# An MoE layer's last gather moved to pass 15, a transposed selection in another PSUM bank, and three 2 MB loads in halves

## The chip, the cores and the metric

The kernel runs on one core of a Trainium2 chip. The metric is the device time of one execution in microseconds. Five engines work beside each other and meet at semaphores: PE (matrix), DVE (vector), ACT (scalar), POOL, and SP, which here only issues the DMAs of the weight stream. SBUF is the on-chip memory, and PSUM with its eight banks takes the results of PE. An f32 matmul of the program is two PE instructions in the trace.

## The reference

One decoder layer on 264 tokens (256 of a prompt, 8 of a sample group): a mixer (gated linear attention and a gated MLP), then a mixture of 32 experts of which each token uses 4, then a gated embedding and a final norm. The change lies in the mixture:

```python
def moe(x, w_router, b_router, w_gate, b_gate, w_up, b_up, w_down, b_down):
    logits = (x @ w_router + b_router).astype(jnp.float32)
    top_v, top_i = lax.top_k(logits, TOP_K)
    wts = jax.nn.softmax(top_v, axis=-1)
...
    def expert_block(args):
        xblk, eid = args
        g = xblk @ w_gate[eid] + b_gate[eid]
        u = xblk @ w_up[eid] + b_up[eid]
        g = jnp.minimum(g, SWIGLU_LIMIT)
        u = jnp.clip(u, -SWIGLU_LIMIT, SWIGLU_LIMIT)
        hmid = (u + 1.0) * (g * jax.nn.sigmoid(SWIGLU_ALPHA * g))
        return hmid @ w_down[eid] + b_down[eid]
```

All is f32. The weights of the experts are 32 x 3 x 4 MB, read once.

## The kernel before

The first 275 us compute the mixer and the router. Then 32 passes (q = 0 to 31) follow, one for each expert. An expert's weights come in six chunks of 2 MB (two each of gate, up and down) into a ring of 8 slots. Chunk m of the whole stream goes to slot m % 8, and SP may issue its load only when chunk m - 8 has been used: the wait is `chunk_used >= m - 7`, a semaphore that PE raises at a chunk's last matmul. The first eight chunks (0 to 7) are loaded beside the mixer, wherever its buffers come free; chunks 8 to 11 are the first that wait for a used chunk (L535's twin at L487), the rest follow in loops (L535), and the last expert's six chunks are loaded as halves of 1 MB each (L550).

A pass takes up to 64 tokens (CAP). In it PE multiplies the gathered tokens `xe` with the gate chunks, then with the up chunks (L917; 8 matmuls, so 16 instructions, for each chunk), ACT copies the rows out of PSUM (L2148), PE turns them (L925), DVE adds the biases and makes the activation (L1691 to L1709), and PE multiplies the result `gs` with the two down chunks (L917). ACT copies the output rows (L2158).

Passes come in pairs. The pass with `half` 1 (16, 18, ... 30 in the second part) also gathers the tokens of the next two experts into both halves of `xe`: 8 matmuls of 32 rows (L935) and 16 of 128 rows (L942), against the 0/1 matrix `Ssel` that DVE has made (L1644). They stand between the last up chunk and the first down chunk, half of them ahead of the turning of the up rows and half behind it. The pass with `half` 0 (2, 4, ... 12, 17, 19, ... 31) adds the outputs of the two experts before it back to the hidden state: PE multiplies them with the turned weight matrix `SWT` (L962, eight results in the banks of `SCATTER = ((0, 4), (5, 6), (7, 2), (1, 0))`), DVE adds each result to `hT` (L1727, semaphore `main.added`), and `turn_selection` (L950) turns the next weights matrix `Swt` into SELECT_BANK, which is bank 7. Bank 7 is the fifth of the eight that DVE adds. DVE makes four of the additions ahead of the activation's last steps (L1691, L1708, L1709) and four behind them.

Pass 14 (WIDE) takes 128 tokens of the expert with the most tokens, so its matmuls have twice the length (L994). Pass 15 has `half` 0, pass 16 computes six more tiles of the embedding's projection (L865). Pass 31 is written out as `last_pass` (L1116, L1104): it works by half chunks, and DVE makes its activation in two halves (L1718 to L1720), so that PE starts the first down chunk after the first of them. Behind it stand the last additions (L983), the gate of the embedding (L1234, from the two 2 MB chunks of `w_ple_gate` loaded at L568), and the norm.

The order on each engine is the order in which the code is written. Loops of four passes (two on DVE for a part) carry passes 2 to 13 and 17 to 28; the others are written out.

## Time and profile before

| | us |
|---|---|
| median of three runs | 1250.92 (1250.82 to 1251.45) |
| profiled execution, its own time | 1249.45 |
| span of its instructions | 1247.7 |
| PE busy | 1205.3 |
| DVE busy | 369.1 |
| ACT busy | 235.3 |
| bytes moved | 455.81 MB, mean 365 GB/s |

### The profile page before, as it was taken

Reading aid. Unit: us, or ns where it says so; the run is one execution under the profiler, and the core shown is the slowest. Engines: PE = TensorE matmul, PEld = TensorE weight load, DVE = VectorE, ACT = ScalarE, POOL = GpSimd, SP = SyncE. Lnnn points to the kernel's source line nnn. Section 1 sums busy time; section 2 is a strip of 40 time slices with the busy share of each in tenths; the row PEclk is TensorE's granted clock in tenths of the full one; section 3 lists DMA queues with packets and bytes.
Section 4 is the critical chain, followed back from the end, with each engine's and each line's share of the span. In section 5 each row is a group of like instructions: output and inputs, shape, how many; then the busy total and the mean of one; then the engine's idle time right before and its main releaser. Section 6 shows DMA issues by size and latency. Waiting matters only on the chain.

```text
span 1247.7 us, 15591 instructions
## 1 busy us (share of the span) xinstructions
PE 1205.3 (97%) x6082; PEld 652.3 (52%) x6082; DVE 369.1 (30%) x984; ACT 235.3 (19%) x454; POOL 22.2 (2%) x60
## 2 busy tenths in 40 slices
PE   8999999999999999999999999999999999999998
PEld 6887888884434344343334544443434434343456
DVE  3427743235221222212121321212122221212136
ACT  2424431123111111111111111111111111111133
POOL 2001100010000000000000000000000000000000
PEclk9999999999999999999999999999999999999999
DMA  9735658558999999999999999999999999999980
GB/s 302 246 123 179 229 178 327 177 223 330 427 427 428 428 428 429 429 429 429 428 429 429 428 424 427 399 428 427 427 428 429 428 429 429 429 429 428 422 318 35
DMA packets 72938, 455.81 MB, mean 365 GB/s; under 512 B 7350, under 2 KB 42340, under 8 KB 47548
## 3 DMA queue, kind: packets, MB, share of 16 engines
q1 hardware_dynamic: 66464, 443.83, 86.5%
q0 software_dynamic: 2736, 9.08, 2.0%
q10 hardware_dynamic: 3692, 2.28, 0.7%
q8 instruction: 31, 0.51, 0.2%
q14 instruction: 15, 0.12, 0.0%
HBM read 449.33 MB, written 5.83 MB: 365 GB/s over the span
## 4 chain that ended last, share of the span: by engine, by line
PE 80%; DMA 14%; DVE 4%; issue 1%; ACT 1%; DVEq 0%; ACTq 0%; SPq 0%
PE bank L917 41%; PE bank L679 17%; DMA ring<-in_w_up_dram 14%; PE bank L942 5%; PE bank L994 3%; PE bank L1234 2%; PE bank L925 2%; PE bank L1116 2%; PE bank L935 2%; PE bank L962 1%; DVE regC L1691 1%; PE bank L865 1%; PE bank L950 0%; DVE hT L1727 0%; PE bank L721 0%
## 5 line engine op out<-in xcount | busy, mean ns | idle before, releaser
L917 PE MATMUL bank<-ring,regC 128*64 128x512 f32 x2880 | 634.8, 595 | 16.6 <-DMA ring<-in_w_up_dram 14.6
L917 PEld LDWEIGHTS bank<-ring,regC 128*64 128x64 f32 x2880 | 199.8, 137 | 404.9 <-issue 371.0
L1691 DVE TENSOR_TENSOR regC<-bank,biasT 128x512 f32<-128x512 f32 x61 | 42.2, 692 | 578.0 <-PE bank L925 576.6
L679 PE MATMUL bank<-regA,ring 128*128 128x264 f32 x832 | 189.5, 386 | 0.0
L679 PEld LDWEIGHTS bank<-regA,ring 128*128 128x128 f32 x832 | 156.3, 190 | 26.6 <-issue 0.8
L2148 ACT ACTIVATE regD<-bank 128x512 f32<-128x512 f32 x62 | 37.0, 597 | 236.9 <-PE bank L917 228.2
L1727 DVE TENSOR_TENSOR hT<-hT,bank 128x264 f32<-128x264 f32 x144 | 56.7, 426 | 78.3 <-PE bank L962 25.3
L2158 ACT ACTIVATE regD<-bank 64x512 f32<-64x512 f32 x60 | 35.5, 592 | 192.2 <-PE bank L917 191.9
L942 PE MATMUL bank<-regC,regB 128*128 128x128 f32 x544 | 69.2, 281 | 0.0
L942 PEld LDWEIGHTS bank<-regC,regB 128*128 128x128 f32 x544 | 63.1, 191 | 3.9
L962 PE MATMUL bank<-regE,regD 128*128 128x264 f32 x224 | 55.9, 393 | 0.0
L2152 ACT ACTIVATE regC<-regC 128x512 f32<-128x512 f32 x31 | 19.5, 630 | 158.6 <-DVE regC L1697 158.6
L962 PEld LDWEIGHTS bank<-regE,regD 128*128 128x128 f32 x224 | 40.3, 190 | 16.8 <-issue 11.4
L994 PE MATMUL bank<-ring,regC 128*128 128x512 f32 x96 | 41.9, 594 | 0.0
L925 PEld LDWEIGHTS bank<-ident,regD 128*128 128x128 f32 x248 | 28.1, 141 | 26.2 <-issue 24.3
L925 PE MATMUL bank<-ident,regD 128*128 128x128 f32 x248 | 38.9, 280 | 0.0
L2138 ACT ACTIVATE regC<-bank 128x512 f32<-128x512 f32 x33 | 18.0, 594 | 84.4 <-PE bank L942 77.9
L994 PEld LDWEIGHTS bank<-ring,regC 128*128 128x128 f32 x96 | 18.0, 190 | 22.4 <-issue 22.3
L679 PE MATMUL bank<-regD,ring 128*128 128x264 f32 x128 | 28.9, 387 | 0.0
L1234 PE MATMUL bank<-regA,ring 128*128 128x264 f32 x128 | 28.9, 387 | 0.0
L1234 PEld LDWEIGHTS bank<-regA,ring 128*128 128x128 f32 x128 | 24.2, 190 | 4.5 <-issue 0.4
L679 PEld LDWEIGHTS bank<-regD,ring 128*128 128x128 f32 x128 | 24.2, 190 | 4.5 <-issue 0.4
(354 smaller groups left out, 687.0 us busy)
## 6 DMA issues: line engine op xcount, KB each, us to landing
ring<-in_w_up_dram SPq DMA_DIRECT2D x62, 2048.0 KB, 24.7
ring<-in_w_down_dram SPq DMA_DIRECT2D x62, 2048.0 KB, 26.1
ring<-in_w_gate_dram SPq DMA_DIRECT2D x62, 2048.0 KB, 21.7
ring<-in_w_in_dram SPq DMA_DIRECT2D x28, 1024.0 KB, 6.7
out_dram<-ring POOLq DMA_DIRECT2D x9, 512.0 KB, 5.9
ring<-in_state_gla_dram POOLq DMA_DIRECT2D x8, 512.0 KB, 4.9
ring<-in_w_o_dram SPq DMA_DIRECT2D x4, 1024.0 KB, 7.7
ring<-in_w_gate_dram SPq DMA_DIRECT2D x4, 1024.0 KB, 30.6
```

The costliest lines, as they stand in the source:

```text
L679: ins = mm(zbank((kind, f))[:, 0:T], front[s][:, k, half * P:(half + 1) * P], rhs[:, k, :], start=(k == 0), stop=(k == KT - 1))
L917: ins = mm(bank[b][n * CAP:(n + 1) * CAP, :], lhs(k + i), by_k[s][:, i, n * 512:(n + 1) * 512], start=(k + i == 0), stop=(k + i == KT - 1))
L925: ins = turn(bank[b][:, j * P:(j + 1) * P], rows_sb[:, which, j * P:(j + 1) * P], ident[:, :])
L935: mm(out[i][j], x2_smp[r, j * P:(j + 1) * P], Ssel[r, NB, places], start=(j == blocks[0]), stop=False, skip_group_check=True)
L942: ins = mm(out[i][j], x2[:, b, f * P:(f + 1) * P], Ssel[:, b, places], start=False, stop=(b == NB - 1), skip_group_check=True)
L962: mm(bank[SCATTER[j][i]][:, 0:T], y_rows[:, i, j * P:(j + 1) * P], SWT[0], start=True, stop=True)\
L994: ins = mm(bank[banks[n]][:, :], lhs[:, k + i, :], by_k[s][:, i, n * 512:(n + 1) * 512], start=(k + i == 0), stop=(k + i == KT - 1))
L1234: ins = mm(bank[GATE_BANKS[f % 4]][:, 0:T], by_col[s][:, kf, (f % HALF) * P:(f % HALF + 1) * P], n3T[:, kf, :], start=(k == 0), stop=(k == ...
L1691: return v.tensor_tensor(out, v_in, bias.to_broadcast([P, HALF, 2, CAP]), ALU.add)
L1727: v.tensor_tensor(hTv[:, f, :], hTv[:, f, :], bank[banks[j][i]][:, 0:T], ALU.add)\
L2148: a(by_tile(rows_sb[:, which, :]), by_row(bank[b][:, :]), ACT.Copy).then_inc(ps.rows_ready, 1)
L2158: ins = a(y_rows[half * CAP:(half + 1) * CAP, i, :], bank[DOWN_ROWS][i * CAP:(i + 1) * CAP, :], ACT.Copy)
```

## The change

Three things are done.

1. **Last gather.** The gather for expert 31 leaves pass 30 and is made in pass 15 (`LAST_AT`), behind `turn_selection`, for 64 places only, into `xe_last`, a part of `regB` that is free. DVE makes its `Ssel` at the start of pass 15 (`select_last`), waits at the end of the pass for the new semaphore `last_gathered` and then makes the `Ssel` of passes 17 and 18; ACT copies the result out of banks 5 and 6 ahead of its copy of `SWT`. Pass 30 has no gather left, and DVE makes its activation in two halves as in the last pass (`up_halves_step`, the former `last_up_step`); PE waits for each half.
2. **Bank.** `turn_selection` writes bank 5 in place of 7 in passes 2, 4, ... 12 and 17, 19, ... 29. It then waits for three additions of DVE, not for five.
3. **Halves.** Chunks 8, 9 and 10 are loaded as two halves of 1 MB. The first waits for `half_used`, raised by PE in the middle of chunks 0, 1 and 2, the second for `chunk_used` as before.

Apart from these, semaphores are merged (`ld_w00` into `ld_router`, `h_sum` and `rms_sum` into `norm_sum`), and the rarely run extra passes gather for themselves.

```diff
@@
+        xe_last = view(regB, NB * D + D // 2, KT, CAP)
@@
+        IN_HALVES = 3
+
         def expert_loads(m):
 
-            return 16 * (m // SLOTS + 1)
+            return 16 * (m // SLOTS + 1 + (m >= SLOTS and m % SLOTS < IN_HALVES))
@@
+        LAST_AT = WIDE + 1
+
+        def select_bank(q):
+
+            return GATHER_BANK if pair_of(q)[1] == 0 and q not in (0, LAST_AT, E - 1) else SELECT_BANK
@@
-            for m in range(SLOTS, early * PER_EXPERT):
+            for m in range(SLOTS, SLOTS + IN_HALVES):
+                for ks, used in ((slice(0, 2), half_used), (slice(2, HALF), chunk_used)):
+                    sp.wait_ge(used, m - SLOTS + 1)
+                    sp.dma_start(by_k[m % SLOTS][:, ks, :], chunk_source(ROT + m // PER_EXPERT, m % PER_EXPERT)[:, ks, :])\
+                        .then_inc(slot_loaded[m % SLOTS], 16)
+            for m in range(SLOTS + IN_HALVES, early * PER_EXPERT):
                 sp.wait_ge(chunk_used, m - SLOTS + 1)
                 load(m)
@@
+                        if first_half and i == 1:
+                            ins.then_inc(half_used, 1)
                     ins.then_inc(ps.used, 1)
@@
                     pe.wait_ge(main.selected, j + 2)
-                    pe.wait_ge(main.added, added + 5)
-                    turn_selection(main)
+                    pe.wait_ge(main.added, added + (3 if select_bank(q) == GATHER_BANK else 5))
+                    turn_selection(main, select_bank(q))
+                    if q == LAST_AT:
+                        gather(slice(0, CAP))[1].then_inc(last_gathered, 1)
                     pe.wait_ge(main.mid_ready, j + 1)
                     pe.wait_ge(main.added, added + 2)
                     weights_step(main, DOWN_ROWS, down, chunks(4, 6))
+                elif q == E - 2:
+                    turn_rows(main, 2 * j + 2, 1, UP_TURNED)
+                    pe.sem_inc(main.gathered, 1)
+                    for half in range(2):
+                        pe.wait_ge(main.mid_ready, j + 1 + half)
+                        weights_step(main, DOWN_ROWS, down, chunks(4 + half, 5 + half))
                 else:
-                    pe.wait_ge(main.selected, j + 1)
+                    pe.wait_ge(main.selected, j + (2 if q == LAST_AT + 1 else 1))
                     gather(blocks=range(HALF // 2))
@@
-                tokens = lambda k: xe[:, k, own]
+                tokens = lambda k: xe_last[:, k, :]
@@
+            def select_last():
+
+                for b in range(NB + 1):
+                    ins = v.tensor_scalar(Ssel[:, b, 0:CAP], iota_c[:, 0:CAP], rankv[:, b, E - 1:E], None, ALU.is_equal)
+                return ins
@@
-                        if q + 2 == WIDE:
+                        if q == LAST_AT:
+                            ins = select_last()
+                        elif q + 2 == WIDE:
                             ins = select_tokens_wide()
-                        elif q < E - 1:
+                        elif q + 2 < E - 1:
                             ins = select_pair(j + 2)
@@
-                    if q < E - 1:
+                    if q < E - 2:
                         up_step(main, j, bass.ds(j, 1))
                     else:
-                        last_up_step(j, bass.ds(j, 1))
+                        up_halves_step(j, bass.ds(j, 1))
@@
+                if q == LAST_AT:
+                    dve.wait_ge(last_gathered, 1)
+                    select_pair(j + 2)
@@
+                if q == LAST_AT:
+                    act.wait_ge(last_gathered, 1)
+                    for i in range(2):
+                        a(xe_last[:, i * HALF:(i + 1) * HALF, :],
+                          bank[GATHER_BANK + i][:, 0:HALF * CAP].rearrange("p (f c) -> p f c", f=HALF), ACT.Copy)
```

On PE, at the end of pass 15, this stands before (`regE,regD` is an addition's matmul, `ident,regA` the turning of the weights, `ring,regC` the first down chunk):

```order
L962 MATMUL bank7<-regE,regD 128x264 [waits main_g_ready]
L962 MATMUL bank2<-regE,regD 128x264
L962 MATMUL bank1<-regE,regD 128x264 [waits main_added,main_rows_ready]
L962 MATMUL bank0<-regE,regD 128x264
L950 MATMUL bank7<-ident,regA 128x128 [waits main_added,main_selected]
L950 MATMUL bank7<-ident,regA 128x128
L950 MATMUL bank7<-ident,regA 128x8
L917 MATMUL bank4<-ring,regC 64x512 [waits slot_loaded6,main_added,main_mid_ready]
```

and this in the changed kernel, at the same place (`regC,regB` is the gather; seven more rows of its 32-row part read like the first two):

```order
L967 MATMUL bank7<-ident,regA 128x128 [waits main_added,main_selected]
L967 MATMUL bank7<-ident,regA 128x128
L967 MATMUL bank7<-ident,regA 128x8
L952 MATMUL bank5<-regC,regB 128x64
L952 MATMUL bank6<-regC,regB 128x64
...
L959 MATMUL bank5<-regC,regB 128x64 x8
L959 MATMUL bank6<-regC,regB 128x64 x8
L932 MATMUL bank4<-ring,regC 64x512 [waits slot_loaded6,main_added,main_mid_ready]
```

The whole gather of 24 matmuls stands between the turning and the first down chunk. On PE in pass 30, from the last up chunk to the first down chunk, this stands before:

```order
L917 MATMUL bank1<-ring,regC 64x512 [waits slot_loaded7]
L917 MATMUL bank1<-ring,regC 64x512 x7
L935 MATMUL bank5<-regC,regB 128x128 [waits main_selected]
...
L942 MATMUL bank5<-regC,regB 128x128 x4
L942 MATMUL bank6<-regC,regB 128x128 x4
L925 MATMUL bank3<-ident,regD 128x128 [waits main_rows_ready]
L925 MATMUL bank3<-ident,regD 128x128 x3
L935 MATMUL bank5<-regC,regB 128x128
...
L942 MATMUL bank6<-regC,regB 128x128 x4
L917 MATMUL bank4<-ring,regC 64x512 [waits slot_loaded0,main_mid_ready]
```

and this in the changed kernel:

```order
L932 MATMUL bank1<-ring,regC 64x512 [waits slot_loaded7]
L932 MATMUL bank1<-ring,regC 64x512 x7
L942 MATMUL bank3<-ident,regD 128x128 [waits main_rows_ready]
L942 MATMUL bank3<-ident,regD 128x128 x3
L932 MATMUL bank4<-ring,regC 64x512 [waits slot_loaded0,main_mid_ready]
L932 MATMUL bank4<-ring,regC 64x512 x7
L932 MATMUL bank4<-ring,regC 64x512 [waits slot_loaded1,main_mid_ready]
```

Only the turning of the up rows is left between the two, and the second down chunk waits for DVE's second half. On SP, from chunk 7 on, the loads stand like this before:

```order
L487 DMA ring<-in_w_gate_dram 128x4096 [waits z_done]
L487 DMA ring<-in_w_up_dram 128x4096 [waits pw_done]
L487 DMA ring<-in_w_up_dram 128x4096 [waits chunk_used] x2
L487 DMA ring<-in_w_down_dram 128x4096 [waits chunk_used] x2
L539 UNCONDITIONAL_BRANCH [waits order_ready]
```

and like this in the changed kernel:

```order
L497 DMA ring<-in_w_up_dram 128x4096 [waits pw_done]
L541 DMA ring<-in_w_up_dram 128x2048 [waits half_used]
L541 DMA ring<-in_w_up_dram 128x2048 [waits chunk_used]
L541 DMA ring<-in_w_up_dram 128x2048 [waits half_used]
L541 DMA ring<-in_w_up_dram 128x2048 [waits chunk_used]
L541 DMA ring<-in_w_down_dram 128x2048 [waits half_used]
L541 DMA ring<-in_w_down_dram 128x2048 [waits chunk_used]
L497 DMA ring<-in_w_down_dram 128x4096 [waits chunk_used]
```

Three DMAs have become six, each first half ahead of the wait for the whole chunk.

## Rows read from the trace of the kernel before

**Rows 1.** The page: GB/s that the DMA engines moved, in 40 slices of 31.2 us.

```profile
GB/s 302 246 123 179 229 178 327 177 223 330 427 427 428 428 428 429 429 429 429 428 429 429 428 424 427 399 428 427 427 428 429 428 429 429 429 429 428 422 318 35
```

**Rows 2.** Chain of waits, passes 10 to 30: start us, us, what released the next.

```profile
565.75 33.63 DMA ring<-in_w_up_dram
...
748.18 13.88 PE bank L917 x64
762.07 5.54 PE bank L865 x24
...
781.05 17.32 PE bank L917 x80
...
1125.40 35.49 DMA ring<-in_w_up_dram
```

**Rows 3.** Windows, pass 16: PE, PEld, DVE, ACT, POOL busy, clock, DMA share, GB/s.

```profile
784.00:786.00 2.00, 2.00 (x12) 0.72 (x10) 0.00 (x0) 0.00 (x0) 0.00 (x0) 1.00 0.68 180
786.00:788.00 2.00, 2.00 (x12) 0.68 (x10) 0.00 (x0) 0.00 (x0) 0.00 (x0) 1.00 0.65 213
...
790.00:800.00 10.00, 10.00 (x50) 3.49 (x48) 0.87 (x2) 0.60 (x1) 0.00 (x0) 1.00 1.00 429
```

**Rows 4.** SP's timeline in pass 16: start us, us, issues of 2 MB loads.

```profile
771.23 4.50 SPq L535 DMA_DIRECT2D ring<-in_w_down_dram  x2
784.82 3.75 SPq L535 DMA_DIRECT2D ring<-in_w_gate_dram  x2
```

**Rows 5.** DMA issues of 784.8 to 784.9 us: KB, us to landing.

```profile
ring<-in_w_gate_dram SPq DMA_DIRECT2D x1, 2048.0 KB, 7.8
```

**Rows 6.** Timeline of PE: six short matmuls; a full gather, in pass 14.

```profile
281.29 0.83 PE L903 MATMUL bank<-regC,ones 128*128 128x32 f32 x6
281.96 0.92 PE L865 MATMUL bank<-pT,ring 128*128 128x264 f32 x3
...
708.95 1.16 PE L935 MATMUL bank<-regC,regB 32*128 32x128 f32 x16
710.04 3.84 PE L942 MATMUL bank<-regC,regB 128*128 128x128 f32 x32
713.72 0.54 PE L950 MATMUL bank<-ident,regA 128*128 128x128 f32 x3
```

**Rows 7.** Chain of waits, chunks 0 to 2 on PE.

```profile
288.28 10.45 PE bank L917 x48
```

**Rows 8.** Windows at the stream's opening, columns as in rows 3.

```profile
290.00:292.00 2.00, 2.00 (x12) 0.70 (x10) 1.10 (x8) 0.00 (x0) 0.00 (x0) 1.00 0.06 20
292.00:294.00 2.00, 2.00 (x12) 0.72 (x10) 1.64 (x10) 0.00 (x0) 0.00 (x0) 1.00 0.60 131
```

**Rows 9.** The stretch of the last expert's half chunks, columns as in rows 3.

```profile
1170.00:1198.60 28.60, 27.23 (x128) 10.90 (x128) 5.74 (x13) 4.37 (x8) 0.00 (x0) 1.00 1.01 420
```

**Rows 10.** Timeline of PE at the end of pass 2.

```profile
361.77 0.59 PE L950 MATMUL bank<-ident,regA 128*128 128x128 f32 x3 [0.64 <-DVE hT L1727]
```

**Rows 11.** Timeline of passes 30 and 31 and of the gate behind them.

```profile
1160.94 3.65 PE L917 MATMUL bank<-ring,regC 128*64 128x512 f32 x16 [0.65 <-DMA ring<-in_w_up_dram]
...
1164.64 0.60 ACT L2148 ACTIVATE regD<-bank 128x512 f32<-128x512 f32 x1 [2.50 <-PE bank L917]
...
1170.21 7.09 PE L917 MATMUL bank<-ring,regC 128*64 128x512 f32 x32
...
1177.13 19.19 SPq L568 DMA_DIRECT2D ring<-in_w_ple_gate_dram  x2
...
1196.48 0.60 PE L925 MATMUL bank<-ident,regD 128*128 128x128 f32 x4
...
1198.45 7.09 PE L1116 MATMUL bank<-ring,regC 128*64 128x512 f32 x32 [1.38 <-DVE regC L1720]
...
1208.35 9.14 PE L1234 MATMUL bank<-regA,ring 128*128 128x264 f32 x40
```

**Rows 12.** DMA issues of 1177.1 to 1177.3 us, columns as in rows 5.

```profile
ring<-in_w_ple_gate_dram SPq DMA_DIRECT2D x1, 2048.0 KB, 29.0
```

More of the change, by code:

```diff
@@ L1094, in last_pass @@
             def last_pass(chunks):
-                j, half, added = E - 1, pair_of(E - 1)[1], returns(E - 1)
-                own = slice(half * CAP, (half + 1) * CAP)
-                tokens = lambda k: xe[:, k, own]
+                j, added = E - 1, returns(E - 1)
+                tokens = lambda k: xe_last[:, k, :]
                 def back(n):
@@ L1212, in _ @@
                 pe.wait_ge(main.selected, E + 2)
+                gather(EXTRA_PLACE)
                 turn_selection(main)
@@ L2131, in _, with gathered_out @@
                 pw_out(f)
-            def gathered_out(ps, item, turned, halves, places=slice(0, P)):
+            def gathered_out(ps, item, turned, halves, places=slice(0, P), weights_bank=SELECT_BANK):
                 act.wait_ge(ps.gathered, item + (2 if ps is main else 1))
```

65 lines of the change are left out of this document (35 added, 30 removed).

## The prediction

> **What bounds the kernel now.** I read the rate of the DMA engines over the span first, then the chain of waits, then windows and SP's timeline at the one place where the rate falls. From the eleventh slice on (312 us) it stands at 427 to 429 GB/s until slice 37, with one visible dip, 399 in slice 26 [rows 1]. The other slices read 422 or more. So the weights of the experts run as one stream at the queue's full rate, and the end of that stream can only move with three things: when it starts, how long it runs dry, and what follows its last bytes.
>
> The chain of waits says the same from the other side. In passes 10 and 29 its pieces are loads of 33.6 and 35.5 us [rows 2], so PE waits for the queue there; around pass 14 the pieces are PE's own. A 2 MB chunk takes 2.097 MB / 428.5 GB/s = 4.9 us and a pass of six 29.4 us.
>
> The dip is the place to understand. From 748.18 us PE goes through without a wait: the down chunks of pass 15, the projection tiles (5.54 us), the up chunks and gather of pass 16, and then its first down chunk at 781.05 [rows 2]. SP issued the last load before that in the piece that ends at 775.7, and the next one only at 784.82 [rows 4], when this first down chunk (the first fifth of the piece of 17.32 us) was used. The queue ran dry meanwhile: 180 and 213 GB/s in two windows of 2 us, 429 afterwards [rows 3], so 2 x (1 - 180/428.5) + 2 x (1 - 213/428.5) = 2.2 us of it are lost. The load issued at 784.82 lands after 7.8 us [rows 5], of which 4.9 are its bytes and 2.9 the cost of an empty queue. From here to pass 31 the queue never runs dry again. Hence the stream's end hangs on PE's work between pass 13, where PE still waits for the queue, and this down chunk, microsecond for microsecond.
>
> **Part 1, gather added in pass 15.** This is in exactly that stretch, with nothing beside it: PE turns the weights, makes the gather, then starts the down chunk, and it had no pause there that a gather of this length could fill. The gather of 128 places in pass 14 runs from 708.95 to the next instruction at 713.72, 4.8 us [rows 6]. The new one has the same 48 instructions at half the length, 64 columns. Does that make it cheaper? Six instructions of only 32 columns with 128x128 weights start (281.96 - 281.29) / 6 = 0.112 us apart [rows 6]; the full gather's 32 of that kind take 3.7 us or 0.115 each. So the length does not set the spacing, and the floor is 8 pairs of 32-row ones (two rows of weights side by side) and 32 others, 40 x 0.112 = 4.5 us. I take **+4.8**, with 4.5 and 5.0 as ends. Behind it SP's issue at 784.82, the six issues before it in passes 15 and 16, ACT's copy of the weights and DVE's next selection move as well. The issue in the middle of pass 15 will find an empty queue too, but that is a part of the same 4.8 us: the later issue decides. DVE's second selection has the whole gate step of pass 16 as cover; without it PE's gather in pass 16 would wait about 1 us.
>
> The Trainium skill, "TensorE: Matmul & The Clock Gate", Back-to-back issue gap, gives a stream of short matmuls a spacing of about 81 ns; by it the gather would take an estimated 40 x 0.081 = 3.2 us and the sum would be 1.6 us lower. The same page's section LDWEIGHTS says the load takes its number of columns / 1.2 in ns, 107 for 128 columns, whatever the matmul's length. The 0.112 of the row above agrees with this and not with the 81.
>
> **Part 2, gather removed in pass 30.** The last up chunk of pass 30 waits for its load (1160.94) and ends at 1164.59; with the gather, PE starts the down chunk at 1170.21 [rows 11]. Without it ACT's copy ends at 1165.24, and from the turning to the first down chunk pass 31 shows what the halved activation needs: 1196.48 to 1198.45, 1.97 us. So the down chunk starts at 1165.24 + 0.05 + 1.97 = 1167.26, which is 2.95 earlier. From there to 1208.35 PE's order has no pause but such small ones, so the rest moves along, less some 0.15 at half chunks that now land just behind PE: 2.8. But the gate's first matmul (L1234) needs the first chunk of `w_ple_gate`, and this was issued at 1177.13 and took 29.0 us [rows 11, 12]: it lands at 1206.1, and 1208.35 - 2.8 = 1205.55 is too early. The queue is full then, so no issue makes it land sooner. What remains is 1208.35 - 1206.15 = **-2.2**. The second chunk comes behind it in time for the fifth tile. Ends: -1.5, if the half chunks hold PE up more, and -2.4.
>
> **Part 3, halves.** Chunk 8 is issued when chunk 0 is used, 3.5 us after PE's start (48 instructions take 10.45 us [rows 7]). The queue is empty by then: 20 GB/s in 290 to 292, 131 in 292 to 294 [rows 8]. Its first half can start 8 instructions sooner, 8 x 10.45 / 48 = 1.7 us, and the second half's issue comes before the first has passed (2.4 us for 1 MB). From there the queue is full. Halves move a little slower: 420 GB/s where the last expert's stand, against 429 [rows 9, 1], 2% of three chunks or 0.3 us. I take **-1.5**, ends -1.8 and 0 (if the start is lost again at the next refill, where SP waits for the down chunk of pass 0). The gain lives through passes 1 to 13, because PE ends them waiting for the queue, and shifts all of the stretch above.
>
> **Part 4, bank.** In pass 2 PE waits 0.64 us for DVE at the turning and then turns 0.6 us; with the turning done earlier it could start the down chunk some 1 us sooner in each pass of that kind [rows 10]. Passes 2 to 12 end in a wait for the queue, which was dry nowhere between; passes 17 to 29 lie behind the last dry spot and end in such a wait too; pass 15, the only one in the stretch that counts, keeps bank 7. The gain is 0; it only deepens the reserve. It would be worth its 1 us if pass 15 had it. The merged semaphores wait for small loads of the first 30 us: 0.
>
> **Sum.** +4.8 - 2.2 - 1.5 = +1.1 us. The profiled execution took 1249.45, so the changed one 1250.6; the median of three lies 1.5 higher, and the same step from there is 1250.9 + 1.1 = **1252.0 us**.
>
> **Rivals.**
> - *The opening gain is lost* (slower). The refill in pass 0 is a second place where PE decides. If the queue runs dry there because it is 1.5 us further on, the halves give nothing, and the sum is +4.8 - 2.2 = +2.6, with the half chunks' 0.3 up to +2.9: 1253.7. It decides from the point where the load issued in pass 0's down part finds less than 2.9 us of work in the queue. The full rate from slice 11 on speaks against it. 0.18.
> - *The dry spot is not PE's* (faster). If something else holds the queue at 785, the gather hides in PE's reserve, and -2.2 - 1.5 = -3.7 remain: 1247.2. That SP's issue stands right behind the down chunk speaks against it. 0.09.
> - *The short gather costs half.* If spacing went with the 64 columns, 40 x 0.056 = 2.2 us, the sum is -1.5: 1249.4. The row of 32 columns speaks against it; the skill's 81 ns would put it between. 0.08.
>
> **How the numbers follow.** The forecast has 0.60, the rivals 0.35; 0.05 is left for what I don't see. The terms' ends give +0.3 to +3.5, and moving one load's landing among 16 engines can shift it by a microsecond either way. The range is 1249.3 to 1254.3: it takes in the forecast, the lost opening and half of the cheap gather. A measurement can tell about 0.2% from no change, so 1248.4 to 1253.4 counts as the same. The forecast gives slower in a tenth, the lost opening in two thirds, the hidden gather gives faster, the rest is shared: faster 0.11, same 0.69, slower 0.20.
>
> **What would show it.** In the changed profile: L952 and L959 in pass 15 take 4.5 to 5.0 us; the queue runs dry twice around passes 15 and 16, in all about 4.8 us longer than now; the first load that waits for PE at 290 us starts 1.7 us sooner; the down chunk of pass 30 starts 2.7 us behind its up chunk's end; L1234 starts on the landing of `w_ple_gate`; L967 waits for DVE in none of the passes with bank 5. The prediction is wrong if passes 15 and 16 leave the rate at 428, if PE waits in pass 16 for the selection, or if the tail gains less than 1.5 us.

## The result, and the profile after

| | before | changed |
|---|---|---|
| median of five runs | 1250.92 us (1250.82 to 1251.75) | 1256.12 us (1255.90 to 1259.48) |
| ratio, 95% interval | | 1.0046, 1.0033 to 1.0059 |
| profiled execution, its span | 1249.45, 1247.7 us | 1255.90, 1254.1 us |
| mean granted clock of the executions | 0.999 (the profiled one) | 0.994 to 0.996 |

The changed kernel is 0.46% slower. The forecast was 1252.0 in a range up to 1254.3: wrong by 4.1 us, and outside the range. Nine more executions later ran from 1252.03 to 1260.56, with a median of 1254.12 (ratio 1.0036, 1.0019 to 1.0052), so the kernel also scatters more than the one before. A ratio here is an estimate from all executions, with its 95% interval, and not the quotient of the two medians (1.0042 in this table); where executions fall into groups the two differ.

The page of the changed kernel answers to [rows 1]. The dip in slice 26 is now two slices wide. Against [rows 1] slices 25 and 26 lack (427 - 379) + (399 - 383) = 64 GB/s over 31.4 us, an estimated 4.7 us of the full rate:

```profile
GB/s 299 235 134 174 231 170 328 181 218 345 406 426 426 429 427 427 429 430 428 428 429 429 428 415 379 383 429 428 427 428 427 431 428 427 427 431 427 422 340 35
```

Its timeline of PE shows the new gather in pass 15 (L952, L959), which answers to the full one in [rows 6], and then pass 30 without a gather and the gate, which answer to [rows 11]. Columns are start, duration, line and form, with the idle time before it in brackets.

```profile
308.11 8.23 PE L932 MATMUL bank<-ring,regC 128*64 128x512 f32 x30 [1.67 <-DVE regC L1740]
...
750.74 0.56 PE L967 MATMUL bank<-ident,regA 128*128 128x128 f32 x3 [0.62 <-DVE hT L1758]
751.09 1.16 PE L952 MATMUL bank<-regC,regB 32*128 32x64 f32 x16
752.17 3.79 PE L959 MATMUL bank<-regC,regB 128*128 128x64 f32 x32
755.88 4.51 PE L932 MATMUL bank<-ring,regC 128*64 128x512 f32 x20
...
1168.61 3.65 PE L932 MATMUL bank<-ring,regC 128*64 128x512 f32 x16 [0.65 <-DMA ring<-in_w_up_dram]
1172.96 0.66 PE L942 MATMUL bank<-ident,regD 128*128 128x128 f32 x4 [0.70 <-ACT regD L2184]
1175.00 8.71 PE L932 MATMUL bank<-ring,regC 128*64 128x512 f32 x32 [1.38 <-DVE regC L1751]
...
1214.76 1.57 PE L1259 MATMUL bank<-regA,ring 128*128 128x264 f32 x6
```

From the gather's first instruction to the down chunk it is 755.88 - 751.09 = 4.79 us. The last down chunks of pass 30 are odd, though: 32 instructions take 8.71 us where [rows 11] has 7.09 for the same ones. Windows show a lower clock there. Columns are as in [rows 3], and the one after the POOL count is the granted clock, a share of 2.4 GHz:

```profile
300.00:307.90 7.90, 6.44 (x55) 2.78 (x51) 5.20 (x16) 2.01 (x4) 0.00 (x0) 1.00 1.00 422
307.90:311.30 3.40, 3.19 (x8) 1.00 (x10) 0.74 (x5) 0.00 (x0) 0.00 (x0) 0.50 1.05 448
...
1166.00:1174.90 8.90, 6.27 (x32) 2.10 (x28) 3.61 (x10) 1.23 (x2) 0.00 (x0) 1.00 1.01 431
1174.90:1178.30 3.40, 3.30 (x8) 1.00 (x10) 1.09 (x4) 0.00 (x0) 0.00 (x0) 0.50 0.97 407
```

In two stretches of 3.4 us PE runs at 1.2 GHz, 8 instructions each where the kernel before has 18 in the same window at a clock of 1.00. One stretch lies in pass 0, behind a wait of 1.67 us for DVE. The other lies in pass 30, behind waits of 0.70 and 1.38 us, where the gather used to stand. A third loss is in the front of the mixer: the first 16 instructions of L694 take 6.04 us from 9.83 in this execution, and 3.80 from 9.78 in the execution that is shown next. (The clock column reads 1.00 there; the durations alone speak for a slow clock.)

That next execution is of the same kernel, profiled with the experiments below under the name changed_again, 1251.7 us of span. It has the stretch at 1.2 GHz in pass 0, but neither of the other two:

```profile
9.78 3.80 PE L694 MATMUL bank<-regC,ring 128*128 128x264 f32 x16 [0.93 <-ACT regC L2006]
...
306.32 10.00 PE L932 MATMUL bank<-ring,regC 128*64 128x512 f32 x38 [1.67 <-DVE regC L1740]
...
1167.22 3.65 PE L932 MATMUL bank<-ring,regC 128*64 128x512 f32 x16 [0.65 <-DMA ring<-in_w_up_dram]
1171.57 0.66 PE L942 MATMUL bank<-ident,regD 128*128 128x128 f32 x4 [0.70 <-ACT regD L2184]
1173.61 7.15 PE L932 MATMUL bank<-ring,regC 128*64 128x512 f32 x32 [1.38 <-DVE regC L1751]
...
1212.28 4.05 PE L1259 MATMUL bank<-regA,ring 128*128 128x264 f32 x17 [0.47 <-DMA ring<-in_w_ple_gate_dram]
```

So the kernel can be followed twice. The table has how much later than before PE starts a place, in each of the two executions:

| PE starts | before | changed | changed_again |
|---|---|---|---|
| first down chunk of pass 0 | 306.30 | +1.81 | +0.02 |
| last up chunk of pass 13 (on its load) | 658.17 | +3.11 | +1.36 |
| first down chunk of pass 15, behind the gather | 748.18 | +7.78 | +6.02 |
| last up chunk of pass 30 (on its load) | 1160.94 | +7.67 | +6.28 |
| first down chunk of pass 30 | 1170.21 | +4.79 | +3.40 |
| first down chunk of pass 31 | 1198.45 | +6.42 | +3.47 |
| gate, L1234 before, L1259 now | 1208.35 | +6.41 | +3.93 |
| end of the span | 1247.7 | +6.4 | +4.0 |

Both columns have the same two steps of the change: +4.7 in pass 15, and -2.88 in pass 30. Most of the rest stands at the stretches at 1.2 GHz: it appears in the front and pass 0, and between the first down chunks of passes 30 and 31 (4.79 to 6.42). Another +0.46 comes at the gate where `w_ple_gate` is late (changed_again only; in the other execution PE is late anyway).

### The profile page after: what moved, and what is told of

Same layout as the page of the kernel before. It is cut to its first block, busy times and chain, and to the rows that moved or that the text cites. A ratio compares the mean times of both kernels' runs of the same rounds, so it can differ in the third digit from the quotient of the medians.

```text
span 1254.1 us, 15604 instructions
## 1 busy us (share of the span) xinstructions
PE 1209.0 (96%) x6082; PEld 664.3 (53%) x6082; DVE 369.1 (29%) x984; ACT 234.6 (19%) x454; POOL 21.3 (2%) x60
## 4 chain that ended last, share of the span: by engine, by line
PE 79%; DMA 17%; DVE 3%; ACT 0%; issue 0%; DVEq 0%; SPq 0%; ACTq 0%
PE bank L932 39%; PE bank L694 17%; DMA ring<-in_w_up_dram 17%; PE bank L959 5%; PE bank L1011 3%; PE bank L1259 2%; PE bank L979 2%; PE bank L942 2%; PE bank L1140 2%; PE bank L952 2%; PE bank L880 1%; PE bank L736 0%; PE bank L1128 0%; PE bank L967 0%; PE bank L766 0%
## 5 line engine op out<-in xcount | busy, mean ns | idle before, releaser
L932 PEld LDWEIGHTS bank<-ring,regC 128*64 128x64 f32 x2880 | 209.4, 137 | 410.6 <-issue 363.3
L694 PE MATMUL bank<-regA,ring 128*128 128x264 f32 x832 | 189.5, 386 | 0.0
L694 PEld LDWEIGHTS bank<-regA,ring 128*128 128x128 f32 x832 | 156.3, 190 | 26.6 <-issue 0.8
L959 PE MATMUL bank<-regC,regB 128*128 128x128 f32 (+1 forms) x544 | 68.9, 281 | 0.0
L959 PEld LDWEIGHTS bank<-regC,regB 128*128 128x128 f32 x544 | 63.1, 191 | 3.7
L694 PE MATMUL bank<-regD,ring 128*128 128x264 f32 x128 | 28.9, 387 | 0.0
L1259 PE MATMUL bank<-regA,ring 128*128 128x264 f32 x128 | 28.9, 387 | 0.0
L1259 PEld LDWEIGHTS bank<-regA,ring 128*128 128x128 f32 x128 | 24.2, 190 | 4.5 <-issue 0.4
L694 PEld LDWEIGHTS bank<-regD,ring 128*128 128x128 f32 x128 | 24.2, 190 | 4.5 <-issue 0.4
```

Source lines behind the costliest of these rows:

```text
L694: ins = mm(zbank((kind, f))[:, 0:T], front[s][:, k, half * P:(half + 1) * P], rhs[:, k, :], start=(k == 0), stop=(k == KT - 1))
L932: ins = mm(bank[b][n * CAP:(n + 1) * CAP, :], lhs(k + i), by_k[s][:, i, n * 512:(n + 1) * 512], start=(k + i == 0), stop=(k + i == KT - 1))
L959: ins = mm(out[i][j], x2[:, b, f * P:(f + 1) * P], Ssel[:, b, places], start=False, stop=(b == NB - 1), skip_group_check=True)
L1259: ins = mm(bank[GATE_BANKS[f % 4]][:, 0:T], by_col[s][:, kf, (f % HALF) * P:(f % HALF + 1) * P], n3T[:, kf, :], start=(k == 0), stop=(k == ...
```

## The experiments

The theory was that the gather costs what was forecast and that stretches at 1.2 GHz make up the rest. Rivals were that the halves cost time themselves, that the gather or its waits cost more than counted, and that the clock is chance. Times of experiments are medians of the executions named; the kernel before was run beside them.

**Parts alone.** `halves_alone` is the kernel before with this, and with `ld_w00` merged into `ld_router` as in the changed kernel:

```diff
+            for m in range(SLOTS, SLOTS + IN_HALVES):
+                for ks, used in ((slice(0, 2), half_used), (slice(2, HALF), chunk_used)):
+                    sp.wait_ge(used, m - SLOTS + 1)
...
+                        if first_half and i == 1:
+                            ins.then_inc(half_used, 1)
```

> The kernel before with the three chunks in halves and nothing else. Theory (clock): the changed kernel lost 5.1 us to three stretches at 1.2 GHz (at 10 to 14 us, in pass 0, in pass 30); the halves by themselves gain the 1.5 us of the prediction. If neither the front nor pass 0 shows half clock here: 1249.4. If pass 0 shows it, the load behind it is late and the gain is lost: 1251. Rival (the halves themselves cost, by the second queue entry and the slower half chunks): 1252.5 with full clock throughout.

Measured: 1250.13 in 11 executions, against 1250.15; ratio 1.0001 (0.9992 to 1.0010). The profile has full clock in the front and in pass 0 and still gains nothing. SP's issues and their time to landing (lines of the view of DMA issues, at 290.30, 292.02, 303.06 and 310.25 us) show how little of the gain arrives:

```profile
ring<-in_w_up_dram SPq DMA_DIRECT2D x1, 1024.0 KB, 5.3
...
ring<-in_w_up_dram SPq DMA_DIRECT2D x1, 1024.0 KB, 7.1
...
ring<-in_w_down_dram SPq DMA_DIRECT2D x1, 2048.0 KB, 10.8
...
ring<-in_w_gate_dram SPq DMA_DIRECT2D x1, 2048.0 KB, 10.1
```

The same loads of the kernel before, issued at 291.91 (chunk 8, whole), 302.94 and 310.14:

```profile
ring<-in_w_up_dram SPq DMA_DIRECT2D x1, 2048.0 KB, 7.9
...
ring<-in_w_down_dram SPq DMA_DIRECT2D x1, 2048.0 KB, 11.6
...
ring<-in_w_gate_dram SPq DMA_DIRECT2D x1, 2048.0 KB, 10.4
```

Chunk 8 is complete at 292.02 + 7.1 = 299.1, against 291.91 + 7.9 = 299.8: only 0.7 us sooner, since the second half takes 7.1 us from its own issue (the first was issued at 290.30 and landed at 295.6). Chunk 11 comes 0.6 us sooner (313.9 against 314.5), and chunk 12, the first refill in pass 0's down part, 0.2 (320.35 against 320.5). The landings of these two lie 6.0 us apart before and 6.5 us with the halves, where the bytes of a chunk take 4.9. In the kernel before that is not a queue run dry. Between 314.5 and 320.5 us it moves 2.56 MB, more than one chunk, with all 16 engines busy (first line: packets, MB, share). The windows from 310 to 322 us follow, before and with the halves:

```profile
q1 hardware_dynamic: 172, 2.56, 100.0%
...
310.00:322.00 12.00, 12.00 (x58) 4.02 (x56) 0.00 (x0) 1.78 (x3) 0.00 (x0) 1.00 1.01 429
...
310.00:322.00 12.00, 12.00 (x60) 4.00 (x58) 0.00 (x0) 1.78 (x3) 0.00 (x0) 1.00 1.00 418
```

So the halves lose an estimated 12 x (1 - 418/429) = 0.3 us of the queue's rate there, and the kernel before nothing. In pass 13 PE's last up chunk starts at 658.58 behind its load, 0.4 us later than before, and 0.1 of this was there at the start of pass 0. What takes the rest of the gain isn't shown.

`gather_alone` is the changed kernel with whole chunks and one bank:

```diff
-        IN_HALVES = 3
+        IN_HALVES = 0
...
-            return GATHER_BANK if pair_of(q)[1] == 0 and q not in (0, LAST_AT, E - 1) else SELECT_BANK
+            return SELECT_BANK
```

> The changed kernel with whole chunks at the opening and bank 7 in every pass, so the moved gather alone. Theory: +4.7 in pass 15, and in pass 30 -2.2 of which half clock behind its pauses gives back 1.0: 1254.6, with the first load that waits for PE at 290 us as before. Rival (the stretches at 1.2 GHz in the front and in pass 0 belong to the gather too, for instance by the place of the code): 1257 to 1258. Rival (the gather is cheap and the halves made the loss): under 1252.

Measured: 1253.49 in 12 executions (1251.89 to 1260.99), ratio 1.0028 (1.0016 to 1.0040). The gather takes 754.18 - 749.38 = 4.80 us, and pass 30 again has 3.4 us at 1.2 GHz behind its pauses:

```profile
1174.30:1177.70 3.40, 3.40 (x10) 0.98 (x8) 0.17 (x1) 0.00 (x0) 0.00 (x0) 0.50 0.96 402
```

It is nearest to the first theory, a microsecond below it. It is 3.3 us slower than the kernel before, where the changed kernel was 5.2 us slower in the first measurement and 3.6 in the second, so the gather with its move causes most of the loss.

**The gather moved on.** `gather_at_29` puts it behind the last dry spot:

```diff
-        LAST_AT = WIDE + 1
+        LAST_AT = E - 3
...
-                if q == LAST_AT:
-                    dve.wait_ge(last_gathered, 1)
-                    select_pair(j + 2)
```

> The changed kernel with the last gather in pass 29 instead of 15. Theory: passes 13 to 16 lose the 4.7 us, and pass 29 lies behind the last dry spot and has a full queue, so its 4.7 us are hidden: 1256.1 - 4.7 = 1251.4. Rival (PE does not catch up between pass 29 and the last chunk): 1256, the down chunks of pass 30 start on PE and not on the load. Rival (the extra wait in passes 15 and 16 was something else than the gather): pass 15's down chunk starts 3 us or more later than in the kernel before although no gather stands there.

Measured: 1251.74 in 12 executions, ratio 1.0024 (1.0011 to 1.0036). That is as forecast, but it hides two populations. The profiled one took 1248.0 at a mean clock of 0.999, with the down chunk of pass 30 at 1168.76, 1.45 us sooner than before; seven of the 12 had a mean clock of 0.995 or less, and they ran up to 1258.06. Most of the gather is hidden in pass 29, but not all: in that profile PE is 0.67 us ahead of the kernel before at 1096.57, and it starts the last up chunk of pass 30 at 1162.38, 1.44 us behind it and without a wait for the load. That leaves 2.1 us. The slow executions show what the clock can take back.

**The projection moved on.** `proj_at_29` is the kernel before with one number changed:

```diff
-        PW_LATE = WIDE + 2
+        PW_LATE = E - 3
```

> The kernel before with the six projection tiles (5.54 us of PE) in pass 29 instead of 16. Theory: the dry spot at 785 us hangs on PE's work between passes 13 and 16, so with 5.5 us less of it SP's issue comes before the queue is empty and the stream's end moves by the 3.4 us that the dry spot costs (2.2 us of lost bytes at least): 1247.5 to 1248.7. Rival (pass 29's tiles are not made up for before the end): 1251 to 1253, PE never waits for a load in pass 30. Rival (the dry spot is not PE's): 1250.9 and the rate dips at 785 all the same.

Measured: 1249.80 in 11 executions, ratio 0.9996 (0.9987 to 1.0004): no difference that can be told, where 1247.5 to 1248.7 was forecast. The dry spot is gone, which shows that it was PE's ([rows 3] had 180 and 213 GB/s):

```profile
784.00:786.00 2.00, 2.00 (x12) 0.72 (x10) 0.00 (x0) 0.49 (x1) 0.00 (x0) 1.00 0.98 418
786.00:788.00 2.00, 2.00 (x12) 0.71 (x10) 0.00 (x0) 0.69 (x2) 0.00 (x0) 1.00 0.96 410
```

Where its gain went can be read in the same profile, beside [rows 11]:

```profile
661.25 3.65 PE L917 MATMUL bank<-ring,regC 128*64 128x512 f32 x16 [0.66 <-DMA ring<-in_w_up_dram]
...
1098.38 3.65 PE L917 MATMUL bank<-ring,regC 128*64 128x512 f32 x16 [1.24 <-DMA ring<-in_w_up_dram]
...
1163.01 3.65 PE L917 MATMUL bank<-ring,regC 128*64 128x512 f32 x16
```

The kernel before starts the same three at 658.17, 1097.24 and 1160.94. A lag of 3.08 us is down to 1.14 behind the place of the dry spot, which was therefore worth 1.9 us and not the 3.4 forecast. It is 2.07 at the last up chunk of pass 30, where PE no longer waits for a load: the tiles in pass 29 cost 0.9 us again. This is the sign of the rival that they are not made up for.

This execution has program code of the kernel before up to pass 15, and it has stretches at 1.2 GHz in the front and in pass 0 all the same:

```profile
11.80:15.10 3.30, 3.30 (x9) 2.49 (x8) 0.88 (x6) 0.86 (x5) 0.00 (x0) 0.50 1.17 216
308.70:312.10 3.40, 3.40 (x10) 0.95 (x12) 0.51 (x3) 0.00 (x0) 0.00 (x0) 0.50 1.02 439
```

So these two stretches do not need the gather or the halves. Whether the kernel before has them in some executions no profile shows, but its mean clock varies too. Of 141 executions of the kernel before, 25 had a mean clock of 0.997 or 0.996, and none had less.

**Pauses filled.** `filler_in_30` gives PE work in the pauses of pass 30:

```diff
+                    keep_busy(3, 6)
                     turn_rows(main, 2 * j + 2, 1, UP_TURNED)
                     pe.sem_inc(main.gathered, 1)
+                    keep_busy(6, 6)
```

with `keep_busy(n, b)` as n transposes of the identity into bank b.

> The changed kernel with nine transposes of the identity into an unused bank in pass 30, three in PE's pause before the turning (0.70 us) and six in its pause before the down chunk (1.38 us); they compute nothing that is used. Theory (PE's pauses in pass 30 bring the clock to 1.2 GHz): 1.2 GHz no longer appears at 1175 us and the first down chunk of pass 30 ends 1.6 us sooner, the front and pass 0 stay as they fall: 1254.5 against 1256.1 of the changed kernel. Rival (the fall comes from something else, such as the half chunks that PE waits for in pass 31, or from chance): the stretch is still there in the profile, the mean clock of the runs stays at 0.995, 1256.

Measured: 1255.76 in 12 executions, ratio 1.0034 (1.0021 to 1.0047). In the median the forecast failed (1254.5). The stretch in pass 30 is gone from the profile, but a longer one is there in pass 15, around the new gather. Timeline of PE, then windows, of filler_in_30:

```profile
748.96 1.16 PE L957 MATMUL bank<-regC,regB 32*128 32x64 f32 x16
750.04 6.40 PE L964 MATMUL bank<-regC,regB 128*128 128x64 f32 x32
756.37 5.97 PE L937 MATMUL bank<-ring,regC 128*64 128x512 f32 x16
```

```profile
744.00:750.80 6.80, 6.18 (x46) 5.06 (x45) 4.83 (x11) 0.44 (x1) 0.00 (x0) 1.00 1.01 434
750.80:761.00 10.20, 10.20 (x40) 6.93 (x40) 1.06 (x6) 0.94 (x3) 0.00 (x0) 0.50 0.48 202
```

Before the fall PE had a wait of 0.62 us, three turnings and 16 instructions of 32 rows; then the gather's 32 instructions over 64 columns take 6.40 us, not 3.79, and the down chunk 5.97 instead of 3.65. These 4.9 us fall in the stretch without reserve. Five executions of filler_in_30 had a mean clock of 0.998 or 0.999 (median 1252.64), six had 0.995 or less. Of the changed kernel itself none of 14 executions was above 0.997.

`filler_everywhere` adds to this `keep_busy(8, 5)` ahead of pass 0's down chunk, and 5, 3 and 3 transposes in the first 10 us.

> As filler_in_30, and with more such transposes in pass 0 (eight, in the 1.67 us before its down chunk) and in the first 10 us (five before the sample rows have landed, three before the prompt rows, three before the first tile). Theory: all three stretches at 1.2 GHz go, the mean clock is 0.998 to 0.999 in nearly every run, and the time is 1256.1 - 5.1 = 1251.0 plus what halves alone did not gain: 1251 to 1252.5. Rival (the gather itself and its waits cost more than counted, the clock only accompanies it): over 1254 at full clock.

Measured: 1258.52 in six executions, ratio 1.0074 (1.0055 to 1.0093), the worst of all, where 1251 to 1252.5 was forecast. `before_with_filler` has the same transposes in the front and pass 0, in the kernel before:

> The kernel before with the transposes in pass 0 and in the first 10 us. Theory: its clock was 0.997 to 0.999 with little to win: 1250.15 - 0.5 = 1249.7, mean clock 0.998 or 0.999 in every run. Rival (PE's work of the front decides nothing, since the mixer waits for loads): 1250.2. Rival (the transposes lengthen the pauses they stand in): 1250.5 to 1251.

Measured: 1253.09 in 12 executions, ratio 1.0018 (1.0009 to 1.0027), slower than either side forecast. Its profile has a pause at the tail that the kernel before has not (0.74 us behind ACT there), for which the trace shows no releaser, and then 6.8 us at 1.2 GHz:

```profile
1208.41 3.89 PE L991 MATMUL bank<-regE,regD 64*128 64x264 f32 x16 [2.93 <-issue]
```

filler_everywhere has such pauses of 1.82 and 3.82 us in the same place; the kernels with nine transposes have not. at_29_with_filler, below, has all the transposes and no such pause. So in two profiles instructions added 900 us earlier go with a stall at the end, and what it waits for isn't shown. One thing stands beside it in the traces: the DMA engines bring 16 KB of program instructions (queue q8) at 1205.6 us in before_with_filler, and at 1205.2 and 1211.2 in filler_everywhere, and each of the three pauses ends 2.7 to 2.9 us behind one of these. That PE waits for its program there is a candidate which no run tests; the kernel before has such a transfer at 1205.8 without a stall.

`at_29_with_filler` has all transposes and the gather in pass 29:

> The last gather in pass 29, with all of the transposes of filler_everywhere. Its profile without them had full clock and 1248.0, its median was 1251.7 at a mean clock of 0.995. Theory: the clock is all that lies between the two, so the median comes to 1248 to 1249, below both kernels, and the spread of the runs shrinks from 10 us to about 3. Rival (the median's loss is in pass 29, where PE is late, whatever the clock): 1251 to 1252.

Measured: 1253.82 in 12 executions, ratio 1.0020 (1.0009 to 1.0030). The forecast of 1248 to 1249 failed, and the theory of the pauses alone fell here: the profile has 10.3 us at 1.2 GHz in pass 29, again around the gather of 64 columns:

```profile
1143.20:1153.50 10.30, 10.30 (x39) 6.49 (x40) 0.00 (x0) 0.94 (x3) 0.00 (x0) 0.50 1.01 428
```

**The gather's length.** The new theory: the clock falls at the gather of 64 columns, right behind short turnings and a wait, and doesn't at the same instructions over 128 columns. `gather_128_columns`:

```diff
-                        gather(slice(0, CAP))[1].then_inc(last_gathered, 1)
+                        gather(slice(0, P))[1].then_inc(last_gathered, 1)
```

> The changed kernel with the gather of pass 15 made for 128 places instead of 64; the second 64 are not used. Theory A: the spacing of the instructions is set by the 128x128 weights, so twice the length costs at most 0.2 us more (the gather of pass 14 takes 4.8), and with twice the columns in the same time PE keeps its clock: no stretch at 1.2 GHz near 750 us, fewer executions under 0.998, median 1255 or less. Theory B: the length matters, the gather takes 2 us more, 1258. Theory C: the clock's falls do not depend on the length, 1256.

> The changed kernel once more, for more executions of it with their mean clock beside those of the runs below. Theory (clock): the executions fall into groups by their mean clock; those at 0.998 or 0.999 lie at 1252, as in filler_in_30 (four at 0.999, median 1252.15), the rest 3 to 7 us above, the median at 1255.5 to 1256.5. Rival (a fixed cost beside the clock): executions at 0.999 lie above 1254.

Measured: gather_128_columns 1254.24 in ten executions (ratio 1.0027, 1.0018 to 1.0036), changed_again 1254.12 in nine. The gather over 128 columns takes 755.82 - 750.91 = 4.91 us, 0.12 more than over 64:

```profile
750.91 1.21 PE L952 MATMUL bank<-regC,regB 32*128 32x128 f32 x16
752.05 3.84 PE L959 MATMUL bank<-regC,regB 128*128 128x128 f32 x32
755.82 4.51 PE L932 MATMUL bank<-ring,regC 128*64 128x512 f32 x20
```

The medians are equal, but the long one never had a mean clock under 0.996, and its slowest execution was 1256.16, not 1260.56. Theory A is borne out in the gather's price and the median, and not in that fewer executions would lie under 0.998: all ten did. For changed_again neither side could be read, since no execution reached 0.998; its median lies under the forecast 1255.5 to 1256.5.

Two kernels move the projection as well. `changed_proj_at_29` has `PW_LATE = E - 3`; `proj_in_29_and_30` has besides the sixth tile in the pause of pass 30.

> The changed kernel with the six projection tiles in pass 29 instead of 16. Theory: the stretch without reserve loses 5.5 us and has gained 4.7, so the down chunk of pass 16 is 0.8 us earlier than in the kernel before; the refill at 785 us is no longer dry; PE's lag of pass 29 is made up in pass 30, which has no gather left. At full clock 1250.9 - 0.9 - 2.2 = 1247.8, with the clock's losses of the pauses in pass 30 up to 1251. Rival (PE's lag of pass 29 reaches the end): 1252 to 1254.

> As changed_proj_at_29, with the last of the six tiles in pass 30, in PE's pause of 1.38 us before the first down chunk, where it is useful work instead of filler. Theory: no stretch at 1.2 GHz at 1175 us, 0.9 us less of PE in pass 29: median 1247.5 to 1249, at a mean clock of 0.998, below both kernels. Rival (the clock falls in another place instead, as it did with the transposes): 1250 to 1252 with a mean clock of 0.996.

Measured: 1251.32 in 12 executions (ratio 1.0011, 1.0001 to 1.0022) and 1253.30 in 11 (1.0007, 0.9995 to 1.0020). Both missed their forecasts (at most 1251, and 1247.5 to 1249). Each had five executions at 0.995 or less. The second has a gap between its good executions (1247.4 to 1250.4 at 0.999) and those at 0.995 or less (1253.3 to 1254.9), and its profile again shows pass 15 at 1.2 GHz, for 10.2 us from 749.4.

**Length and pauses together.** `full_columns_and_filler` is the changed kernel with 128 columns and the nine transposes; `full_columns_proj_at_29` moves the projection too; `full_columns_at_29` puts this gather in pass 29, with the projection in its old place. All three have the nine transposes.

> The changed kernel with the gather of pass 15 over 128 columns (the second 64 unused) and with the nine transposes of filler_in_30 in pass 30. Theory (the 64-column gather brings the clock down in pass 15, the pauses bring it down in pass 30): no execution under a mean clock of 0.996, where filler_in_30 had 6 of 12 at or under 0.995, and the median falls from 1255.8 to 1252.5. Rival (chance, whatever the columns): a third or more of the executions at 0.995 or less, median 1255.

> As full_columns_and_filler, with the six projection tiles in pass 29. Theory: changed_proj_at_29 had 5 of 12 executions at 0.995 or less, at 1253.8 in the median, and the others at 1250.3; now all belong to the others: 1250.0, about the kernel before (1250.2 to 1250.5) or a little under it. Rival (chance): 1251.3 as changed_proj_at_29.

> The last gather in pass 29 over 128 columns, with the nine transposes in pass 30. Theory: gather_at_29 had 10 of 12 executions at 0.996 or less; now none under 0.996, and the median is that of its full-clock executions, 1249.4, against 1250.2 to 1250.5 of the kernel before. Rival (chance): 1251.7 as gather_at_29, mean clocks of 0.993 to 0.996 as often as there.

Measured: 1253.24 in eight executions (ratio 1.0027, 1.0017 to 1.0038), 1249.62 in 11 (0.9993, 0.9984 to 1.0002) and 1248.97 in 11 (0.9995, 0.9985 to 1.0004). None of the 30 had a mean clock under 0.996. The last was run again, and with whole chunks:

> full_columns_at_29 once more. Theory: in its profile the down chunk of pass 30 ends 2.4 us sooner than in the kernel before, so the median lies 1 to 1.6 us under the kernel before, ratio 0.9987 to 0.9993. Rival (the first measurement was luck of the clock): ratio 0.9997 to 1.0003.

> full_columns_at_29 with the opening chunks whole. Theory: halves alone gave 1.0001, since the refill in pass 0 takes the gain back, so this is the same as its neighbour within 0.3 us. Rival (the halves give their 1.5 us where PE's reserve is larger): 1.0 to 1.5 us slower than its neighbour.

Measured: 1249.14 in 11 executions against 1250.75 of the kernel before, ratio 0.9988 (0.9979 to 0.9997); with whole chunks 1249.89, ratio 0.9993 (0.9984 to 1.0002). So full_columns_at_29 beats the kernel before by about a tenth of a per cent in the second measurement; the interval of the first takes in 1. The medians with and without halves lie 0.75 us apart, inside the scatter. In the profile of the second measurement the gather stands in pass 29 at full clock, and the pauses of pass 30 are 0.22 and 0.72 us:

```profile
1141.45 1.21 PE L957 MATMUL bank<-regC,regB 32*128 32x128 f32 x16
1142.59 3.84 PE L964 MATMUL bank<-regC,regB 128*128 128x128 f32 x32
...
1168.62 0.66 PE L947 MATMUL bank<-ident,regD 128*128 128x128 f32 x4 [0.22 <-ACT regD L2188]
1169.11 0.82 PE L683 MATMUL bank<-ident 128*128 128x128 f32 x6
1170.65 7.09 PE L937 MATMUL bank<-ring,regC 128*64 128x512 f32 x32 [0.72 <-DVE regC L1758]
```

The mean clocks of all executions, by what the program has:

| moved gather over | executions | at 0.995 or less |
|---|---|---|
| 64 columns, nine measurements | 91 | 36 |
| 128 columns, six measurements | 62 | 0 |
| none (halves_alone, proj_at_29, before_with_filler) | 34 | 0 |

The table has a weak side: most of its two groups were measured at different times. Beside each other stand gather_128_columns with 0 of 10 and three kernels of 64 columns with 12 of 32 (changed_again, changed_proj_at_29, proj_in_29_and_30). In the two later measurements, which had no kernel of 64 columns, 5 of 46 executions of the kernel before lay at 0.997 or less, against 20 of 95 in the others. Nor is the length the only condition: gather_alone has the gather of 64 columns in pass 15 too, and one of its 12 executions lay at 0.995 or less, against six of 14 of the changed kernel.

The transposes in pass 30 show beside it. With the gather in pass 15, the projection in pass 16 and the bare pauses, 2 of 36 executions reached 0.998 (gather_alone; none of changed, changed_again and gather_128_columns); with transposes in pass 30 12 of 26 did (filler_in_30, filler_everywhere, full_columns_and_filler). Of the six profiles with the bare pauses three have the stretch there (changed, gather_alone, changed_proj_at_29), of the eight with transposes none. That this holds in each execution is an inference, since a profile shows one execution.

The mean clock doesn't explain all of the scatter either. Executions of the changed kernel and gather_alone at 0.997 took 1252.02 to 1255.89 us, and one of full_columns_and_filler at 0.997 took 1257.24.

## Why the prediction was wrong

**What bounds the kernel: right for added work.** The end hangs on PE's work between pass 13 and pass 16. With 5.5 us less of it the dry spot disappears (proj_at_29), and the gather's 4.7 us reach pass 30 nearly whole (the table's third and fourth rows). The rival that the dry spot is not PE's is out. "Microsecond for microsecond" holds only in this direction: 5.5 us less gave 1.9, which is all that the dry spot cost.

**Part 1, gather added, +4.8: right.** 4.79 by the rows, +4.66 between the two places in the table. Twice the columns cost 0.12 us more, so the rival that a short gather costs half is out, and so is a spacing below 0.112 us: 4.79 us over the 40 spacings of the prediction are 0.120 each.

**Part 2, gather removed, -2.2: right at full clock.** The down chunk starts 2.88 us sooner (forecast 2.95), and of this 0.53 is lost up to the gate (forecast 0.75), where PE waits for `w_ple_gate` as foretold. In the execution of the result the half clock took 1.6 us of it back (8.71 instead of 7.09).

**Part 3, halves, -1.5: wrong, it is 0** (1250.13 against 1250.15). This is the term of the sum that was mis-sized. Two steps failed. I gave the whole chunk the 1.7 us by which its first half starts sooner; "the second half's issue comes before the first has passed" holds, but that half took 7.1 us to land, and the chunk gained 0.7 us. And what was gained did not live through passes 1 to 13: 0.2 us of it are left when chunk 12 lands in pass 0. That is the outcome of the rival *the opening gain is lost*, but not its mechanism as I wrote it. I had set its threshold at 2.9 us of work in the queue, halves_alone had 313.9 - 310.25 = 3.7 us left there, and its rate fell by an estimated 0.3 us only. Where the rest went stays open.

**Part 4, bank, 0: right as far as the rows go,** since no run has the bank alone. In pass 2 the wait of 0.64 us of [rows 10] is gone, and from the second half of the scatter to the down chunk it takes 363.25 - 360.83 = 2.42 us, against 362.30 - 359.18 = 3.12. By the prediction's argument the 0.7 us do not reach pass 13, because PE waits for the queue there in both kernels.

**The sum.** With the halves at 0 it is +2.6, near the rival's 1253.7 and inside the range. Nearly all of that is the gather's +4.8 - 2.2. The executions that kept their clock agree: 1252.64 and 1252.63 at 0.998 or more (filler_in_30 and full_columns_and_filler), against 1250.15 and 1250.45 of the kernel before at such clocks, so +2.2 to +2.5. The two kernels have transposes in pass 30 besides; the changed kernel itself had no such execution.

**What was missing: the clock.** The step that failed is the unspoken one in "PE's order has no pause but such small ones, so the rest moves along": I took all durations from a trace at a clock of 1.00 and kept them. The change takes work out of PE where it filled two waits (pass 30), and puts its shortest matmuls behind a wait in the one stretch where each microsecond counts (pass 15). Both places went with 1.2 GHz in a part of the executions, at a price of 1.6 us for the one (the result's profile) and 4.9 for the other (filler_in_30). The result is 5.2 us slower than the kernel before in the first measurement and 3.6 in the second, so beside the +2.6 there are 2.6 and 1.0 us for which the sum had no term. That the clock is all of this is an inference: neither profile of the changed kernel has the stretch in pass 15, the one of the result has its three in the front, pass 0 and pass 30, and why the clock falls in one execution and not in the next stays open. The Trainium skill, "TensorE: Matmul & The Clock Gate", section HAM oscillation, warns of a loop in which PE waits for a DMA in each round and the clock comes down again every time. The trace agrees only in part: the waits here are of 0.70 us for ACT and 1.38 us for DVE, and the clock fell behind them in three profiles of six. Nothing in the profile of before pointed to it, since its clock stood at 1.00 through the same wait of 1.67 us in pass 0.

## What to carry to other kernels

Before an edit is costed by durations of a full-clock trace, ask what it leaves PE with: a wait that was filled by the removed work, or short matmuls behind a wait, can cost as much through the clock as the edit moves, and the cost shows only in some executions, so look at the mean clock of every run, not at one profile. If short matmuls are bound by their weights, lengthening them to the full width is nearly free (0.12 us here) and went with a steadier clock. Move work not only out of the tail but to where the transfers have reserve: the same gather cost 4.7 us in pass 15 and 2.1 in pass 29. Taking work out of such a stretch gains only as much as the dry spot cost (1.9 of 5.5 us here). And the gain of a load's earlier start has to be followed to its landing and past the next loads (1.7 us at the issue, 0.7 at the landing, 0 in the time).

## What the runs showed of the hardware

- The same program lands in different clock patterns from one execution to the next: the changed kernel ran at mean clocks of 0.993 to 0.997 and in 1252.03 to 1260.56 us. In the profiles a stretch at 1.2 GHz lasted 3.4 us in pass 0 and pass 30, 6.8 us at the tail and 10.2 or 10.3 us around the gather of 64 columns (three profiles).
- Columns that nobody uses may be worth something: no execution of 62 with 128 columns fell to 0.995, 36 of 91 with 64 columns did; measured beside each other it is 0 of 10 and 12 of 32.
- Nineteen extra instructions of PE in the front and in pass 0 (before_with_filler) went with a pause of 2.93 us without a releaser 900 us later, and with 2.75 us in the median.
- The time between two landings can exceed what the bytes take although the queue is full: two 2 MB loads landed 6.0 us apart while it moved 429 GB/s, where the bytes of one take 4.9. A 1 MB load issued 1.7 us behind another took 7.1 us to land, the first 5.3.
- The spacing of f32 instructions with 128x128 weights hardly depends on the columns: 0.112 us with 32, and a gather in 4.79 us with 64 and 4.91 us with 128.
